# Product-key experts: V rows gathered by tokens, summed on four column groups in PSUM, gathers issued four V then four U, units unrolled

## What was changed

The index and coefficient matrices of a unit (128 tokens x 16 experts) are regrouped: a product with a 0/1 pattern spreads them to 128x128 (IM, CM), and a small matmul with another 0/1 matrix turns them so that partition (t, k) holds expert k of token t of a group of eight. So V gather number `slot` brings the 16 rows of eight tokens. One VectorE product (place_coefs) writes the 16 stationary matrices ST of 128x32 at once, and TensorE multiplies each with its V slot, four of them on the four column groups of 32; the sums stay in PSUM for the eight heads of a token tile (two banks), and ScalarE copies them to OACC at the tile's end. The diagonal matrices and VectorE's addition to OACC are gone. GpSimd issues four V gathers and then four U gathers in turn; V slot numbers are shifted by four, and queries 4 to 15 are kept in the weight buffer, so that four V gathers of unit 0 go out before the scores are done. The selection of unit 2, before made in one piece ahead of the units, runs between the z of unit 1. All loops are unrolled.

```diff
+BATCH = 4
+TILE_ENDS = (7, 15, 17)
-GEXP_AT = (7, 11)
+GEXP_AT = (7, 13)
+    spread = row % 8 == col // TOPK
+    group = row // 8 == 4 * (slot % BATCH) + slot // BATCH
+    place = tok % QUAD == 8 * (tok // QUAD) + row // TOPK
...
-        Q = carve(RING * D, [16, TOK])
-        KT = carve(RING * D + 16 * TOK, [2, HEADS, NKEYS])
+        Q4 = carve(RING * D, [4, TOK])
+        KT = carve(RING * D + 1536, [2, HEADS, NKEYS])
...
+        def v_slot(k):
+            return (k + BATCH) % RING
...
 TensorE
+            def regroup_indices(u):
+                pe.wait_ge(s_im, u + 1)
+                if u > 0:
+                    pe.wait_ge(s_vidx, u)
+                pe.matmul(ps[:, 6, 0:TOPK], IM.rearrange("p t k -> p (t k)"), GROUP8, start=True, stop=True).then_inc(s_ixp, 1)
+            def regroup_coefs(u):
+                pe.wait_ge(s_cm, u + 1)
+                if u > 0:
+                    pe.wait_ge(s_st, u)
+                pe.matmul(ps[:, 7, 0:TOPK], CM.rearrange("p t k -> p (t k)"), GROUP8, start=True, stop=True).then_inc(s_cfp, 1)
...
-                def unit(u, e):
-                    pe.wait_ge(acc_free, u + 1)
-                    for k in range(TOPK):
-                        pe.wait_ge(v_land[k % RING], u * 32 + 16 * (k // RING + 1))
-                        pe.wait_ge(s_diag, u * 16 + (k + 1))
+                for lu in range(UNITS):
+                    u = u0 + lu
+                    regroup_coefs(u)
+                    if lu + 1 < UNITS:
+                        regroup_indices(u + 1)
+                    if lu % 8 == 0:
+                        pe.wait_ge(acc_free, 2 * (3 * layer + lu // 8))
+                    pe.wait_ge(s_st, u + 1)
+                    for q in range(TOPK // BATCH):
                         for i in range(2):
-                            m = pe.matmul(ps[:, 4 + 2 * e + i, :], DG[:, k % NDIAG, :],
-                                          RVV[:, k % RING, i * 512:(i + 1) * 512], start=(k == 0), stop=(k == TOPK - 1))
-                        m.then_inc(v_free, 1)
+                            for j in range(BATCH):
+                                k = BATCH * q + j
+                                if i == 0:
+                                    pe.wait_ge(v_land[v_slot(k)], u * 32 + 16 * (k // RING + 1))
+                                m = pe.matmul(ps[QUAD * j:QUAD * (j + 1), 4 + i, :], ST[:, k, :],
+                                              RVV[:, v_slot(k), i * 512:(i + 1) * 512], start=(lu % 8 == 0 and q == 0),
+                                              stop=(lu in TILE_ENDS and q == 3), skip_group_check=True)
+                        m.then_inc(v_free, BATCH)
...
 ScalarE
+                def expert_rows(lu):
+                    tile = rows_of(lu)
+                    act.wait_ge(v_free, RING + 16 * (u0 + lu + 1))
+                    for i in range(2):
+                        act.activation(OACC[:, tile, i * 512:(i + 1) * 512], ps[:, 4 + i, :], ACT.Copy).then_inc(acc_free, 1)
...
-                    act.wait_ge(s_coef, u + 1)
-                    for k in range(TOPK):
-                        act.wait_ge(v_free, u * 16 + (k + RING - NDIAG + 1))
-                        act.activation(DG[:, k % NDIAG, :], ident[:], ACT.Copy, scale=CF[:, e, k:k + 1]).then_inc(s_diag, 1)
...
 VectorE
+                def spread_coefs(u):
+                    v.wait_ge(s_sel, u * NSEL + NSEL)
+                    v.wait_ge(s_gelu, u + 1)
+                    v.tensor_tensor(CM, GL[:, u % 2, :].unsqueeze(1).broadcast_to([P, 8, TOPK]), GT[:, u % 2], ALU.mult).then_inc(s_cm, 1)
+                def place_coefs(u):
+                    v.wait_ge(s_cfp, u + 1)
+                    v.tensor_tensor(ST[:].rearrange("p (q j) m -> p q j m", q=4),
+                                    ps[:, 7, 0:TOPK].rearrange("p (q j) -> p q j", q=4).unsqueeze(3).broadcast_to([P, 4, BATCH, QUAD]),
+                                    PLACE.unsqueeze(2).broadcast_to([P, 4, BATCH, QUAD]), ALU.mult).then_inc(s_st, 1)
...
-                V.chain(v.memset(OACC, 0.0))
-                for _ in choose(u0 + 2, 0, layer):
-                    pass
...
+                def unit(lu):
+                    u = u0 + lu
+                    if lu == UNITS - 1:
+                        spread_coefs(u)
+                        place_coefs(u)
+                        return
+                    if lu == 0:
+                        chosen = itertools.chain(choose(u + 2, layer), ends(u + 2), choose(u + 3, layer))
                     else:
+                        chosen = choose(u + 3, layer) if lu + 3 < UNITS else iter(())
+                    for k in range(TOPK):
+                        if k == 2:
+                            spread_coefs(u)
+                            if 0 < lu and lu + 2 < UNITS:
+                                choose_ends(u + 2)
+                        if k == 3:
+                            spread_indices(u + 1)
+                        if k == 5:
+                            place_coefs(u)
+                            v_indices(u + 1)
...
+                        z_of(u + 1, k)
...
+                        for _ in range((2 if k >= 6 else 0) if lu == 0 else (1 if k >= 3 else 0)):
+                            next(chosen, None)
-                    v.tensor_tensor(oa, oa, ps[:, 4 + 2 * e:6 + 2 * e, :].rearrange("p b n -> p (b n)"), ALU.add).then_inc(acc_free, 1)
...
 GpSimd
-                for k in range(TOPK):
-                    get_u(u0, k, 0)
-                for k in range(RING):
-                    get_u(u0 + 1, k, 1)
-                pool.wait_ge(bank_ready, GROUP[f"sc{layer}"] + 9)
-                for e in range(2):
-                    for k in range(TOPK):
-                        get_v(u0 + e, k, e)
-                        if e == 1 or k >= RING:
-                            get_u(u0 + e + 1, k, 1 - e)
-                with pool.Fori(0, UNITS // 2 - 2) as i:
-                    for e in range(2):
-                        for k in range(TOPK):
-                            get_v(i * 2 + (u0 + 2 + e), k, e)
-                            get_u(i * 2 + (u0 + 2 + e + 1), k, 1 - e)
...
+                for k in range(TOPK):
+                    get_u(0, k)
+                for k in range(BATCH):
+                    get_v(0, k)
+                for k in range(12):
+                    get_u(1, k)
+                for k in range(BATCH, TOPK):
+                    get_v(0, k)
+                    if k < 2 * BATCH:
+                        get_u(1, k + 8)
+                for lu in range(1, UNITS):
+                    for q in range(TOPK // BATCH):
+                        for k in range(BATCH * q, BATCH * (q + 1)):
+                            get_v(lu, k)
+                        if lu + 1 < UNITS:
+                            for k in range(BATCH * q, BATCH * (q + 1)):
+                                get_u(lu + 1, k)
```

More of the change, by code:

```diff
@@ L1 @@
+import itertools
 from contextlib import ExitStack
@@ L200, in build, with scores, query_of @@
         KEYF, IDX, GATE = sm[:, 8:10], sm[:, 10:12], sm[:, 12:14]
-        SCALL = W[:].rearrange("p s c m -> p (s c m)")[:, 8192:8192 + UNITS * 256].rearrange("p (u n) -> p u n", u=UNITS)
-        ADR = (scr[:].rearrange("p a b -> p (a b)"), DG[:].rearrange("p a b -> p (a b)"))
+        GT = carve(sel0 + 2048, [2, 8, TOPK])
+        IM = carve(sel0 + 2304, [8, TOPK])
+        CM = carve(sel0 + 2432, [8, TOPK])
+        def scores(layer):
+            o = (8192, 0)[layer]
+            return W[:].rearrange("p s c m -> p (s c m)")[:, o:o + UNITS * 256].rearrange("p (u n) -> p u n", u=UNITS)
+        def query_of(layer, m):
+            QB = W[:, 2 * layer].rearrange("p c m -> p (c m)")[:, 0:12 * TOK].rearrange("p (m t) -> p m t", m=12)
+            return Q4[:, m] if m < 4 else QB[:, m - 4]
+        ADR = (scr[:].rearrange("p a b -> p (a b)"), ST[:].rearrange("p a b -> p (a b)"))
         FM = DC * TOK
@@ L335, in build @@
         later_queries(0)
+        tiles[WT["q0"]] = (tiles[WT["q0"]][0], GROUP["sc0"] + 8)
         ada_tiles("ad9")
@@ L495, in norm, with project @@
                 done(m)
-            def project(stage, wt, n_out, rhs, first=0, norm_of=None, mixed=False):
+            def project(stage, wt, n_out, rhs, first=0, at=0, norm_of=None, mixed=False):
                 for m0 in range(first, first + n_out):
@@ L501, in project @@
                         load_wait(t)
-                    o = group(stage, m0 - first)
+                    o = group(stage, at + m0 - first)
                     for k in range(DC):
@@ L550, in experts @@
                     for half in range(2):
-                        m = pe.matmul(o[:, (2 * h + half) * P:(2 * h + half + 1) * P], Q[:, 2 * h + half, 0:P], KT[:, half, h, :],
+                        m = pe.matmul(o[:, (2 * h + half) * P:(2 * h + half + 1) * P], Q4[:, 2 * h + half, 0:P], KT[:, half, h, :],
                                       start=True, stop=True)
                 done(m)
```

(150 more changed lines are left out.)

105 lines of the change are left out of this document (50 added, 55 removed).

## The program it belongs to

```python
def peer_ffn(h, wq, k1, k2, u_tab, v_tab):      # 8 heads, top 16 of 128*128 experts each
    q = (hc @ wq).reshape(-1, PEER_HEADS, D_QUERY)
    s1 = einsum('chd,hkd->chk', q[..., :half], k1); s2 = einsum('chd,hkd->chk', q[..., half:], k2)
    v1, i1 = top_k(s1, 16); v2, i2 = top_k(s2, 16)
    sc, ci = top_k(v1[..., :, None] + v2[..., None, :], 16)     # of 16*16
    eidx = e1 * N_KEYS + e2;  gate = softmax(sc)
    z = gelu(einsum('cd,chkd->chk', hc, u_tab[eidx]))
    coef = gate * z
    return einsum('chk,chkd->cd', coef, v_tab[eidx])
```

## The kernel as it stood

| | |
|---|---|
| median of 3 runs | 2580.36 us (2579.58 to 2596.1) |
| profiled execution | 2579.5 us, its span 2577.4 us |
| PE busy | 2064.5 us (80%) |
| DVE busy | 1431.8 us (56%) |
| ACT busy | 539.4 us (21%) |
| POOL (GpSimd) busy | 1163.8 us (45%) |
| queue of the indirect gathers | 604.05 MB, 59.7% of 16 engines' span |
| HBM traffic | 721 MB, mean 280 GB/s |
| gathers U, V | 576 and 576, issue to landing 6.6 us (median) |

### One profiled run, no edit

One profiled execution on the slowest core, in us unless ns is written; L12 is line 12 of the kernel. 1 busy time (PEld: TensorE's weight loads), 2 busy tenths in 40 slices (PEclk: granted clock), 3 DMA queues, 4 the chain that ended last, 5 costly groups with the idle time before them and its releaser, 6 DMA issues.

```text
span 2577.4 us, 27554 instructions
## 1 busy us (share of the span) xinstructions
PE 2064.5 (80%) x7728; PEld 1191.4 (46%) x7728; DVE 1431.8 (56%) x3385; ACT 539.4 (21%) x1197; POOL 1163.8 (45%) x1215
## 2 busy tenths in 40 slices
PE   6998787877778777898599898779587877778777
PEld 3776532333323222575399897457232322323223
DVE  1043667777777654414751533835677777777643
ACT  2211222222222211213221211012222222222211
POOL 2000477777777776100000000004577777777772
PEclk8999888989899889998789887789898989899899
DMA  8753789999999999324000001435799999999995
GB/s 365 292 202 135 285 340 410 410 410 409 410 410 410 409 406 406 131 107 169 28 1 1 1 1 62 139 151 181 263 408 410 410 410 410 410 410 410 402 379 208
DMA packets 177203, 722.17 MB, mean 280 GB/s; under 512 B 19808, under 2 KB 20192, under 8 KB 170336
## 3 DMA queue, kind: packets, MB, share of 16 engines
q0 software_dynamic: 165888, 604.05, 59.7%
q1 hardware_dynamic: 9072, 108.80, 10.9%
q10 hardware_dynamic: 2160, 8.24, 0.8%
HBM read 715.01 MB, written 6.01 MB: 280 GB/s over the span
## 4 chain that ended last, share of the span: by engine, by line
PE 58%; DMA 24%; DVE 8%; issue 6%; ACT 2%; POOL 2%; DVEq 0%; POOLq 0%; SPq 0%; ACTq 0%
PE ps L595 27%; PE ps L509 15%; DMA ARENA<-in_peer_v,CURV 13%; DMA ARENA<-in_peer_u,CURU 9%; PE ps L715 5%; POOL ARENA L1703 2%; DMA W<-in_w_ada 1%; PE ps L697 1%; PE ps L468 1%; PE ps L478 1%; ACT DG L996 1%; PE ps L565 1%; DVE ARENA L1444 1%; DVE W L1554 1%; PE ps L791 1%
## 5 line engine op out<-in xcount | busy, mean ns | idle before, releaser
L595 PE MATMUL ps<-ARENA,DG 128*128 128x512 f32 x2304 | 1134.7, 642 | 364.5 <-ACT DG L996 247.3
L1703 POOL DMA_INDIRECT ARENA<-in_peer_u,CURU x576 | 591.8, 1027 | 1147.6 <-DVE GX L1269 951.2
L595 PEld LDWEIGHTS ps<-ARENA,DG 128*128 128x128 f32 x2304 | 447.1, 203 | 1050.9 <-issue 657.2
L1298 DVE SCALAR_TENSOR_TENSOR ARENA<-ARENA 128x1024 f32<-128x1024 f32 x576 | 703.3, 1224 | 406.8 <-DMA ARENA<-in_peer_u,CURU 404.7
L1703 POOL DMA_INDIRECT ARENA<-in_peer_v,CURV x576 | 556.2, 966 | 228.7 <-issue 138.6
L996 ACT ACTIVATE DG<-ident,CF 128x128 f32<-128x128 f32 x576 | 219.4, 398 | 807.9 <-PE ps L595 705.6
L509 PE MATMUL ps<-H,W 128*128 128x288 f32 x1024 | 258.2, 415 | 2.8 <-DVEq L1632 2.8
L509 PEld LDWEIGHTS ps<-H,W 128*128 128x128 f32 x1024 | 198.7, 195 | 58.3 <-DVEq L1632 3.0
L715 PE MATMUL ps<-W 128*128 128x128 f32 (+1 forms) x1088 | 128.4, 283 | 0.0
L715 PEld LDWEIGHTS ps<-W 128*128 128x128 f32 (+1 forms) x1088 | 126.2, 197 | 2.3 <-issue 0.9
L509 PE MATMUL ps<-ARENA,W 128*128 128x288 f32 x512 | 127.0, 412 | 0.0
(11 more groups left out here) (252 smaller groups left out, 1635.5 us busy)
## 6 DMA issues: line engine op xcount, KB each, us to landing
W<-in_w_ada SPq DMA_DIRECT2D x24, 2048.0 KB, 11.3
W<-in_peer_wq SPq DMA_DIRECT2D x8, 2048.0 KB, 8.2
W<-in_conv_w_in SPq DMA_DIRECT2D x6, 2048.0 KB, 14.6
ARENA<-in_peer_u,CURU POOLq DMA_INDIRECT x576, 6.6
ARENA<-in_peer_v,CURV POOLq DMA_INDIRECT x576, 6.6
W<-in_conv_w_out SPq DMA_DIRECT2D x2, 2048.0 KB, 10.1
W<-in_rwkv_wr SPq DMA_DIRECT2D x2, 2048.0 KB, 13.0
W<-in_rwkv_wk SPq DMA_DIRECT2D x2, 2048.0 KB, 9.7
```

Source lines behind the costliest of these rows:

```text
L595: m = pe.matmul(ps[:, 4 + 2 * e + i, :], DG[:, k % NDIAG, :], RVV[:, k % RING, i * 512:(i + 1) * 512], start=(k == 0), stop=(k == TOPK - 1))
L1298: v.scalar_tensor_tensor(RU[:, k % RING, :], RU[:, k % RING, :], 1.0, h, ALU.mult, ALU.mult, accum_out=ZB[:, e, k:k + 1]).then_inc(s_z, 1)
L1703: pool.indirect_dma_start(ring[:, k % RING, :], None, tab, bass.IndirectOffsetOnAxis(ap=idx[:, k:k + 1], axis=0)).then_inc(landed[k % RING ...
```

## Timing with the edit

Slower: a run takes 13.5% more time than it did.

| | before | after |
|---|---|---|
| median | 2579.97 us (2575.63 to 2596.1) | 2932.69 us (2926.9 to 2936.88) |
| span of the profiled execution | 2577.4 us | 2928.3 us |
| ratio after / before | | 1.135, 95% interval 1.130 to 1.141 |

The change costs 353 us. Some executions run over 1.5% longer than the fastest of the same kernel, and no comparison here uses them. These are the lines of the page after the change that answer to the earlier trace rows; L1761 is the gather on GpSimd, L1360 the z on VectorE, L646 the narrow matmuls. Columns as in the page before; a slice is now 73.2 us.

A forecast was written before the change was run, and what follows sets the result against it. The prediction took DMA to bound most of both expert stages, so only edges or a new gap could move the time: 2580 + 180 (stall) - 46 (edges), about 2710 us, range 2610 to 2780.

The forecast's parts named there:

- That DMA bounds the expert stages and a faster TensorE brings nothing: Both expert stages: DMA at 410 GB/s takes 41.0 us for a unit's 32 gathers, which a faster TensorE cannot shorten.
- The new stall at V gather 8: GpSimd waits 7 us for late coefficients; DMA idles some 5 to 6 us a unit, +180 us for 33 units.
- eight narrow matmuls: In the wait before V gather 8: about 2.2 us of the 12.2 us, with four column groups overlapping.
- The gain at the edges: Stage edges: 8 us a layer from the last unit's matmuls, perhaps 15 from earlier gathers and unit 2's selection; together -46 us.
- the tail: Last unit's matmuls, 29.4 us behind the last U gather, shrink to about 9 and await V's landings, saving 8 us a layer.
- The way to the other side: Coefficients come before GpSimd reaches V gather 8, the queue stays full, only the edges' gain remains: about 2535 us; faster 0.17.

## Review

### Why the prediction was wrong

The main cause, outright: GpSimd, which issues the gathers, became slower than the DMA that it feeds, in two ways of like size. Coefficients that are placed late leave it standing for 7.4 us a unit at the ninth V gather (V gather 8), and gathers issued four V, then four U, are held by VectorE's z, 0.22 us in the mean over all gathers, or 7.0 us a unit where the kernel before had 1.6. With the stall alone removed the changed kernel took 2760 us, with the holds alone removed 2781, and with both removed 2544 instead of 2933. The time was forecast as 2710 us, 2610 to 2780.

1. **That DMA bounds the expert stages and a faster TensorE brings nothing: right for the kernel before.** The expert matmuls' busy time fell by 468 us and the kernel lost 353. In the version without stall and holds the plateau was 404 to 412 GB/s, as before. After the change itself the bound is no longer DMA but GpSimd.

2. **The new stall at V gather 8: right in its mechanism, too small.** The prediction said that V gather 8 needs coefficients which are now placed only after the fifth z of the next unit, that 12.2 us must fit into four issues, that GpSimd stands still for 7 us, and that DMA loses 5 to 6 us of this. The trace shows 12.6 us and 7.9 us at the unit read. With only the holds removed, so that only this stall was left, a unit took 48.6 us instead of 41.0, so the DMA lost 7.6 us a unit. The term that was mis-sized is plainly seen: eight narrow matmuls (16 instructions) were put at 2.2 us and took 3.7. The granted TensorE clock was 0.50 in them, which is the lower of its two levels, 1.2 and not 2.4 GHz; TensorE had done nothing for 8.9 us before. Sixteen narrow matmul instructions of the same shape in an earlier stage of the kernel before, at a granted clock of 1.00, took 1.92 us. The eight matmuls (L646) in the chain of waits (start us, us, what) and in a window after the change, and the earlier sixteen in a window before (window, length, busy time of PE, PEld, DVE, ACT and POOL, granted clock, DMA share, GB/s):

```profile
740.42 3.67 PE ps L646 x16
```

```profile
740.42:744.10 3.68, 3.68 (x20) 1.10 (x24) 3.68 (x11) 0.00 (x0) 0.00 (x0) 0.50 0.09 35
```

```profile
152.62:154.54 1.92, 1.92 (x17) 0.41 (x16) 1.63 (x6) 0.00 (x0) 0.00 (x0) 1.00 0.81 154
```

   7.6 us for 33 units are 251 us; with the 31 us that the edges gave (point 5) and the 2575 us of the kernel before beside it, that makes 2795 us, against the 2781 us measured with the stall alone. The stall by itself thus ends at the upper edge of the range.

3. **What failed: GpSimd's own time was left out of the sum.** The prediction let a gather cost what DMA needs, 1.28 us, and never asked what it costs GpSimd: 0.94 us and a gap of 0.30 make 1.24 us, a margin of 0.04 us. The holds that use up this margin stood in the sum at nothing. A gather that begins while VectorE runs a z (two inputs from SBUF, 1.22 us) is held until that z ends and then takes another 0.81 us. Such gathers are not new: they were 48% of all in the kernel before, from 600 to 1000 us, and 48% in the same kernel with the order of four. What grew is how early in the z they begin, and so the hold, from 0.10 to 0.52 us each. Why fours do this was not tested apart; the timelines show z that follow one another in bursts, as U gathers issued in fours land in fours, and GpSimd, which runs on, falls into them. With the stall alone removed by placing the coefficients two z earlier, the mean gather was 1.18 us (1.20 in the expert stage) instead of 0.94, a unit took 48.2 us, and the kernel 2760 us. That z is what holds the gathers was shown by making z with an instruction of the same length that reads one tensor: the mean gather fell to 0.94 us and 152 us went, though the stall remained. That the order is what brings them together was shown both ways: the old kernel with the order of four alone went from about 2580 to 2762 us, and the changed kernel with earlier coefficients went from 2760 to 2563 us when its gathers alternated.

   The Trainium skill, page "SBUF — State Buffer", section "Who interferes with whom", says that a VectorE instruction with two SBUF inputs contends with a GpSimd instruction that reads SBUF, since its second input comes through a read interface that the two share, and it calls the shared port pair an exclusive lock. The traces agree with the contention: the gathers end 0.80 to 0.82 us after the z, and a reduction with one input holds none. They show it one way only: a z lasts 1.22 to 1.23 us in the kernel before also where a gather began ahead of it. The same section infers that `tensor_tensor`, which takes only the read interface, does not disturb the writing of descriptors; here z is a `scalar_tensor_tensor`, and the gather as a whole is held, by up to 1 us. Which part of the gather waits, no run shows.

4. **The sum of the two.** Stall alone: +7.6 us a unit; holds alone: +7.2 us; both: +12.4 us, a little less than the sum, since z that run while GpSimd stands still hold no gather (with the stall removed the gathers begun inside a z rose from 99 to 134 per 400 us), and later issues shorten the stall (7.4 us a unit with holds, 9.1 without). For 33 units 12.4 us are +409 us; less the gain of about 31 us at the edges (point 5) that is 378 us, against 353 measured.

5. **The gain at the edges: there, smaller.** Forecast were 46 us; the version without stall and holds was 31 us faster than the kernel before, in one execution each. The one that places coefficients earlier and alternates took 0.991 of the time before, interval 0.988 to 0.994, so it was 14 to 31 us faster, with some holds left. The fuller head shows in the windows (columns as in point 2), before and then after the change:

```profile
300.00:320.00 20.00, 2.75 (x26) 2.52 (x24) 12.62 (x41) 5.09 (x10) 9.38 (x10) 0.65 0.80 316
320.00:340.00 20.00, 18.60 (x38) 8.12 (x39) 14.77 (x44) 4.76 (x13) 11.27 (x10) 0.83 0.55 189
```

```profile
300.00:320.00 20.00, 9.65 (x67) 6.48 (x65) 12.97 (x39) 5.04 (x7) 12.88 (x12) 0.80 0.98 389
320.00:340.00 20.00, 11.99 (x31) 1.87 (x32) 19.27 (x65) 0.21 (x1) 11.54 (x11) 0.69 0.98 381
```

   And the tail, from the chain of waits after the change: the last U gather lands at 2881.6 us and the last expert matmuls end at 2907.5, 26 us later, against 32.5 us before (2523.95 to 2556.4): 6.6 us a layer, where 8 were forecast. First the line before, then those after:

```profile
2517.32 6.63 DMA ARENA<-in_peer_u,CURU
```

```profile
2875.58 6.00 DMA ARENA<-in_peer_u,CURU
...
2905.54 1.92 PE ps L646 x10
```

6. **The way to the other side**, that coefficients would come before GpSimd reaches V gather 8 and only the edges' gain be left, did not happen. It is nearly what the variant with earlier coefficients and alternating gathers does (2563 us).

What stays open: whether the second input or the long output of z holds the gather (the reduction lacks both), why the order of four makes gathers begin early in a z, and how much of the stall the late placing would cost with alternating gathers, which was not run.

### What to carry to other kernels

When software-issued gathers run close to the DMA's rate, cost the issuing engine too: its time for one gather, the gap, and how early in a two-input VectorE instruction such as this z it can begin; here 41 to 51% of the gathers met one in either order, and how early they did made the difference. Grouping transfers can make their consumer work in bursts, and it shortens the distance in issues between a producer's last input and the first gather that waits for its result; count that distance in issues against the latency of the way round. An in-order issuer that stands still stops both streams, the one that is blocked and the one that is not. Matmuls that end an idle time of TensorE should be costed at the lower clock: here they took 3.7 us instead of 1.9.

### What the runs showed of the hardware that was not expected

- A gather on GpSimd that began inside a two-input VectorE instruction of 1.22 us took up to 1.96 us (600 to 1000 us) instead of 0.94 and ended about 0.81 us after that instruction. Alternating gathers also meet z, but mostly near its end: in the kernel before a V gather that began at 403.30 us, 0.22 us ahead of a z, took 0.93 us, and the U gather at 404.54, 0.2 us before that z's end, 1.01 us. The excess was 0.04 to 0.05 us a gather, against 0.22 to 0.27 in groups of four. It was not always so small: 0.13 us a gather from 360 to 600 us in the changed kernel with earlier coefficients and alternating gathers.
- Narrow matmuls on four column groups cut the expert matmuls' busy time by 41%, and with TensorE mostly idle the mean granted clock of the stretch fell from 0.91 to 0.66. In the eight matmuls that the blocked V gather waits for it was 0.50, after 8.9 us without work, which lengthened the one chain that had to be short.
